# Two compressions' first layer as plain fp32 on four column groups, in a reordered mixing stage

## The diff under test

Three things. (1) `cmp1` no longer uses split slabs: its products read `raw` in plain fp32, one product per chunk in place of three. The 16 chunks are dealt to four groups of 32 output columns, each summed in its own 32 partitions. The windows' inputs are padded from 30 to 32 columns and no longer split. The slab's slot in the ring is given back when TensorE is through, and no split is done for it (`LOC` counts the split slabs). (2) The output of the layer is copied out without the GELU; `cmpt` multiplies by a matrix `fold` that sums the four groups while it turns, and the GELU is applied behind it. (3) The steps of the stage have another order: `cmp1 k` stands before `proj sq1`, `cmp1 v` before the fourth scores, and the selected branch's second tile of tokens comes before its first.

```diff
-          ("xpe", "k"), ("proj", 0, "nq1"), ("rope", 0, "sq0"), ("xpe", "v"), ("proj", 0, "sq1")]
-    scores, turned, weighted = in_rounds(0, [(a, t) for a in ("slc", "win", "swa") for t in range(NT)])
+          ("xpe", "k"), ("proj", 0, "nq1"), ("rope", 0, "sq0"), ("xpe", "v"), ("cmp1", "k")]
+    scores, turned, weighted = in_rounds(0, [("slc", 1), ("slc", 0)] + [(a, t) for a in ("win", "swa") for t in range(NT)])
     gate = [[("gate", n)] for n in range(8)]
-    S += [("rope", 0, "nq1"), ("cmp1", "k")] + scores[0] + [("rope", 0, "sq1"), ("cmp1", "v")] + scores[1] + turned[0]
-    S += gate[0] + [("cmpt", "k")] + scores[2] + weighted[0] + turned[1]
-    S += gate[1] + [("cmp2", "k"), ("cmpt", "v")] + scores[3] + weighted[1] + turned[2]
-    S += gate[2] + [("cmp2", "v"), ("rope", 0, "kc")] + scores[4] + weighted[2] + turned[3]
-    S += gate[3] + [("cs", 0)] + scores[5] + weighted[3] + turned[4]
+    S += scores[0] + [("proj", 0, "sq1"), ("rope", 0, "nq1"), ("cmpt", "k")] + scores[1] + [("rope", 0, "sq1")] + turned[0]
+    S += gate[0] + [("cmp2", "k")] + scores[2] + weighted[0] + turned[1]
+    S += gate[1] + [("cmp1", "v"), ("rope", 0, "kc")] + scores[3] + weighted[1] + turned[2]
+    S += gate[2] + [("cmpt", "v")] + scores[4] + weighted[2] + turned[3]
+    S += gate[3] + [("cmp2", "v"), ("cs", 0)] + scores[5] + weighted[3] + turned[4]
...
+            _split[0] += key[0] != "cmp1"
+            LOC.append(_split[0])
...
-            if s >= RING:
-                sp.wait_ge(lo_ready, s - RING + 1)
+            if s >= RING and slabs[s - RING][0] == "cmp1":
+                sp.wait_ge(slab_done, s - RING + 1)
+            elif s >= RING:
+                sp.wait_ge(lo_ready, LOC[s - RING])
...
             def split(s, it=0, free=True):
 
+                if slabs[s][0] == "cmp1":
+                    return
...
                     pb = await_bank(act, st)
-                    nc.scalar.activation(cmp_h[:, v, :], pb[0:2 * NCMP, 0:T], ACT.Gelu_apprx_tanh).then_inc(freed(st), 1)
+                    nc.scalar.activation(cmp_h[:, v, :], pb[:, 0:T], ACT.Copy).then_inc(freed(st), 1)
...
-                    pe.wait_ge(xpel_ready, v + 1)
+                    pe.wait_ge(xpe_ready, v + 1)
                     for half in range(2):
                         s = SL[st + (half,)]
-                        weights(s)
+                        pe.wait_ge(raw_ready[s % RING], RAWC[s])
                         for i in range(8):
-                            c = (8 * half + i) * 30
-                            mm = group(pb[0:2 * NCMP, 0:256], 1, lambda k, lo: (xpe_lo if lo else xpe_hi)[:, v, c:c + 30],
-                                       lambda k, lo: w(s, lo)[:, i * 256:i * 256 + 256], first=(half == 0 and i == 0),
-                                       last=(half == 1 and i == 7))
+                            r = slice(32 * (i % 4), 32 * (i % 4) + 32)
+                            mm = MM(pb[r, 0:256], xpe[v][:, 256 * half + 32 * i:256 * half + 32 * i + 32], raw[:, s % RING, i * 256:i * 256 + 256],
+                                    start=(half == 0 and i < 4), stop=(half == 1 and i >= 4), skip_group_check=True)
                         mm.then_inc(slab_done, 1)
...
                     for m in range(2):
-                        mm = nc.tensor.transpose(pb[:, m * P:m * P + 2 * NCMP], cmp_h[:, v, m * P:m * P + P], ident[0:2 * NCMP, 0:2 * NCMP])
+                        mm = MM(pb[:, m * P:m * P + 32], cmp_h[:, v, m * P:m * P + P], con("fold"), start=True, stop=True, skip_group_check=True)
```

More of the change, by code:

```diff
@@ L50 @@
 NGAIN = _at
-CONST1 = [("ident", 128), ("perm64", 128), ("perm32", 128), ("perm96", 128), ("inv64", 1), ("blk", 8),
+CONST1 = [("ident", 128), ("perm64", 128), ("perm32", 128), ("perm96", 128), ("inv64", 1), ("blk", 8), ("fold", 32),
           ("causal", 256), ("cmp_vis", 256), ("cos_a", 256), ("sin_a", 256), ("band", 256), ("cmp_mask", 256)]
@@ L102, in constants @@
     put("blk", (rows[:, None] // CP == np.arange(8)[None, :]).astype(np.float32))
+    put("fold", (rows[:, None] % 32 == np.arange(32)[None, :]).astype(np.float32))
     q, k = np.arange(P)[:, None], np.arange(P)[None, :]
@@ L288, in two_blocks @@
         kcR = sb("kcR", [P, 2, CP])
-        xpe_hi, xpe_lo = hid_hi[:, 0:2, 0:480], hid_lo[:, 0:2, 0:480]
         scr = sb("scr", [P, 9728])
@@ L325, in two_blocks @@
         rgt = sb("rgt", [P, 2, T])
-        cmp_h = rgt[0:2 * NCMP, :, :]
+        cmp_h = rgt
         o_tmp = turn_s
@@ L332, in two_blocks @@
         x2 = wflat[:, 0:1024].rearrange("p (v g t) -> p v g t", v=2, g=2)[:, :, :, :]
-        xpe = wflat[:, 1024:1024 + 480]
+        xpe = [wflat[:, at:at + 512] for at in (1024, 0)]
         vblk = wflat[:, 1536:2048]
@@ L380, in two_blocks @@
         negm_ready, pv_done, o_free = sem("negm_ready"), sem("pv_done"), sem("o_free")
-        xpe_ready, xpeh_ready, xpel_ready = sem("xpe_ready"), sem("xpeh_ready"), sem("xpel_ready")
+        xpe_ready = sem("xpe_ready")
         cs_ready, cexp_ready, cp_ready = sem("cs_ready"), sem("cexp_ready"), sem("cp_ready")
@@ L399, in two_blocks @@
         RAWC, _fill = [], [0] * RING
+        LOC, SPLITS, _split = [], [], [0]
         def slab(key, loads=1):
             s = len(slabs)
+            _split[0] += key[0] != "cmp1"
+            LOC.append(_split[0])
+            if key[0] != "cmp1":
+                SPLITS.append(s)
             SL[key] = s
@@ L672, in wh @@
         def wh(s):
-            return w_hi[:, s % SPLIT, :]
+            return w_hi[:, (LOC[s] - 1) % SPLIT, :]
         def wl(s):
-            return w_lo[:, s % SPLIT, :]
+            return w_lo[:, (LOC[s] - 1) % SPLIT, :]
         def halves(ap):
@@ L828, in body @@
                     step = kinds
-                    sp.wait_ge(lo_ready, n - RING + 1 + BODY * it)
+                    sp.wait_ge(lo_ready, LOC[n - RING] + BODY * it)
                     view = (cols if kind in ("g", "u", "f") else rows)(kind, f)
@@ L991, in split @@
             def split(s, it=0, free=True):
+                if slabs[s][0] == "cmp1":
+                    return
                 act.wait_ge(raw_ready[s % RING], RAWC[s] + 16 * (BODY // RING) * it)
                 if free:
-                    act.wait_ge(slab_done, s - SPLIT + 1 + BODY * it)
+                    act.wait_ge(slab_done, SPLITS[LOC[s] - 1 - SPLIT] + 1 + BODY * it)
                 n = width(s)
                 c0 = 1024 if s < RING else 0
-                nc.scalar.activation(w_hi[:, s % SPLIT, c0:n], raw[:, s % RING, c0:n], ACT.Copy).then_inc(hi_ready, 1)
+                nc.scalar.activation(wh(s)[:, c0:n], raw[:, s % RING, c0:n], ACT.Copy).then_inc(hi_ready, 1)
             def split_first_half(s):
@@ L1237, in _ @@
                         nc.scalar.activation(vm[:, t, :], pb[:, :], ACT.Copy, scale=rcol[:, 0, 1, t:t + 1]).then_inc(freed(key), 1)
[L1238 to L1241, removed]
                 elif kind == "cmp1":
@@ L1251, in _ @@
                     for m in range(2):
-                        src = pb[:, m * P:m * P + 2 * NCMP].rearrange("p (g c) -> p g c", g=2)
+                        src = pb[:, m * P:m * P + 32].rearrange("p (g c) -> p g c", g=2)[:, :, 0:NCMP]
                         if st[1] == "k":
-                            last = nc.scalar.activation(gkT[:, m, :, 0:NCMP], src, ACT.Copy)
+                            last = nc.scalar.activation(gkT[:, m, :, 0:NCMP], src, ACT.Gelu_apprx_tanh)
                         else:
-                            last = nc.scalar.activation(gvT[:, m, :, :, 0:NCMP], src.unsqueeze(2).to_broadcast([P, 2, 4, NCMP]), ACT.Copy)
+                            last = nc.scalar.activation(gvT[:, m, :, :, 0:NCMP], src.unsqueeze(2).to_broadcast([P, 2, 4, NCMP]), ACT.Gelu_apprx_tanh)
                     last.then_inc(freed(st), 1)
@@ L1352, in split @@
             def split(s, it=0):
-                dve.wait_ge(hi_ready, s + 1 + BODY * it)
+                if slabs[s][0] == "cmp1":
+                    return
+                dve.wait_ge(hi_ready, LOC[s] + BODY * it)
                 n = width(s)
                 c0 = 1024 if s < RING else 0
-                V.tensor_tensor(w_lo[:, s % SPLIT, c0:n], raw[:, s % RING, c0:n], w_hi[:, s % SPLIT, c0:n].bitcast(f32),
+                V.tensor_tensor(wl(s)[:, c0:n], raw[:, s % RING, c0:n], wh(s)[:, c0:n].bitcast(f32),
                                 ALU.subtract).then_inc(lo_ready, 1)
@@ L1663, in _ @@
                     if v:
-                        dve.wait_ge(xpel_ready, v)
+                        dve.wait_ge(xpe_ready, v)
                     pe0 = GROW["cmp_pe_" + st[1]]
-                    out_v = xpe.rearrange("p (a b g c) -> p a b g c", a=2, b=8, g=2)
+                    out_v = xpe[v].rearrange("p (a b g c) -> p a b g c", a=2, b=8, g=2)
+                    V.memset(out_v[:, :, :, :, NCMP:CP], 0.0)
                     for g in range(2):
@@ L1669, in _ @@
```

(12 more changed lines are left out.)

## The computation

```python
# blocks: 15 windows of 32 tokens, each 64 wide, for 2 groups; i is the layer
hidden = gelu_tanh((blocks + cmp_pe).reshape(..., 32 * 64) @ cmp_w1)   # 2048 -> 256
k_cmp  = hidden @ cmp_w2                                               # 256 -> 64
```

## Where the time went without the edit

| what | value |
|---|---|
| device time, median of 3 (lowest, highest) | 1281.95 us (1279.13, 1282.4) |
| the profiled execution: its own time | not listed apart from the three |
| the profiled execution: span, first to last instruction | 1277.6 us |
| TensorE matmul busy (PE) | 1252.2 us, 98% |
| VectorE busy (DVE) | 810.5 us, 63% |
| ScalarE busy (ACT) | 613.4 us, 48% |
| slabs split by ScalarE and by VectorE | 198 each |
| granted TensorE clock, mean | 0.999 |
| 16 DMA engines' share, main queue | 52.3% |

### Its profile

The page is one execution under the profiler, slowest core; times in us unless marked ns, Lnnn a source line. Parts: engine busy times, 40 slices in busy tenths (PEclk is TensorE's granted clock), DMA queues, the critical chain, the costliest instruction groups (busy, mean ns, idle before and its releaser), DMA issues. The chain is left out here.

```text
span 1277.6 us, 21605 instructions
## 1 busy us (share of the span) xinstructions
PE 1252.2 (98%) x8858; PEld 1151.6 (90%) x8858; DVE 810.5 (63%) x965; ACT 613.4 (48%) x836; POOL 86.5 (7%) x73
## 2 busy tenths in 40 slices
PE   8999999999999999999999999999999999999997
PEld 7999999989898999999998889999999978999996
DVE  5665556676866655556798756555459976655554
ACT  5443436473436443435744554444465364544443
POOL 0000001100000000001432000000014210000000
PEclk9999999999999999999999999999999999999999
DMA  9565666463236565556535056655644334565560
GB/s 284 191 208 195 195 161 165 156 199 101 98 108 206 178 194 188 190 175 187 166 108 165 16 179 201 196 177 187 189 134 149 91 131 148 166 197 175 187 197 33
DMA packets 181461, 209.94 MB, mean 164 GB/s; under 512 B 32537, under 2 KB 158097, under 8 KB 181265
## 3 DMA queue, kind: packets, MB, share of 16 engines
q1 hardware_dynamic: 180944, 208.52, 52.3%
q10 hardware_dynamic: 448, 0.46, 0.1%
HBM read 207.92 MB, written 1.05 MB: 164 GB/s over the span
## 5 line engine op out<-in xcount | busy, mean ns | idle before, releaser
L1357 DVE TENSOR_TENSOR w_lo<-raw,w_hi 128x2048 fp32r<-128x2048 f32 (+2 forms) x198 | 441.7, 2234 | 271.1 <-ACT w_hi L998 270.7
L998 ACT ACTIVATE w_hi<-raw 128x2048 fp32r<-128x2048 f32 (+2 forms) x198 | 367.8, 1861 | 234.6 <-PE bank L1879 215.6
L1879 PE MATMUL bank<-n_hi,w_hi 128*128 128x256 f32 (+1 forms) x1600 | 455.5, 285 | 1.2 <-DVE w_lo L1357 1.2
L1879 PE MATMUL bank<-n_hi,w_lo 128*128 128x256 f32 (+1 forms) x1600 | 452.5, 283 | 0.0
L1879 PE MATMUL bank<-n_lo,w_hi 128*128 128x256 f32 (+1 forms) x1600 | 452.5, 283 | 0.0
L1879 PEld LDWEIGHTS bank<-n_hi,w_hi 128*128 128x128 f32 (+1 forms) x1600 | 305.1, 191 | 5.1 <-DVE w_lo L1357 2.1
L1879 PEld LDWEIGHTS bank<-n_lo,w_hi 128*128 128x128 f32 (+1 forms) x1600 | 305.2, 191 | 2.3 <-issue 0.5
L1879 PEld LDWEIGHTS bank<-n_hi,w_lo 128*128 128x128 f32 (+1 forms) x1600 | 305.1, 191 | 0.0
L1879 PE MATMUL bank<-w_hi,hid_hi 128*128 128x512 f32 (+1 forms) x472 | 182.3, 386 | 1.3 <-DVE hid_lo L1430 1.1
L1879 PE MATMUL bank<-w_lo,hid_hi 128*128 128x512 f32 (+1 forms) x472 | 180.6, 383 | 0.0
L1879 PE MATMUL bank<-w_hi,hid_lo 128*128 128x512 f32 (+1 forms) x472 | 180.2, 382 | 0.0
(11 more groups left out here) (259 smaller groups left out, 1527.6 us busy)
## 6 DMA issues: line engine op xcount, KB each, us to landing
raw<-in_w_ff_dram SPq DMA_DIRECT2D x64, 1024.0 KB, 5.3
raw<-in_w_in_dram SPq DMA_DIRECT2D x31, 1024.0 KB, 5.4
raw<-in_ffn_down_dram SPq DMA_DIRECT2D x22, 1024.0 KB, 5.0
raw<-in_ffn_up_dram SPq DMA_DIRECT2D x21, 1024.0 KB, 5.3
raw<-in_ffn_gate_dram SPq DMA_DIRECT2D x20, 1024.0 KB, 5.4
raw<-in_w_out_dram SPq DMA_DIRECT2D x12, 1024.0 KB, 5.2
raw<-in_w_uq_dram SPq DMA_DIRECT2D x8, 576.0 KB, 4.1
raw<-in_w_in_dram SPq DMA_DIRECT2D x12, 256.0 KB, 4.0
```

Of the source, the lines that this page charges most:

```text
L998: nc.scalar.activation(w_hi[:, s % SPLIT, c0:n], raw[:, s % RING, c0:n], ACT.Copy).then_inc(hi_ready, 1)
L1357: V.tensor_tensor(w_lo[:, s % SPLIT, c0:n], raw[:, s % RING, c0:n], w_hi[:, s % SPLIT, c0:n].bitcast(f32), ALU.subtract).then_inc(lo_ready, 1)
L1879: mm = MM(out, stat(k, a), mov(k, b), start=(first and k == 0 and n == 0), stop=(last and k == K - 1 and n == 2), skip_group_check=True)
```

## Forecast, written ahead of the run

It took TensorE, issuing without a gap, as the stage's limit: 7.5 us saved in two layers against 10 us of stands, a little worse than even. It predicted 1283.5 us, range 1274.5 to 1290.

## On the chip

Change in run time: +0.6%.

The changed kernel takes 1288.3 us (median; 1286.53 to 1290.91), the kernel before took 1280.76 us in the runs beside it: ratio 1.006, 95% interval 1.0042 to 1.0077. The change makes the kernel 0.6% slower, about 7.5 us.

What follows compares the result with a forecast made beforehand.

Steps and rivals of the forecast that it cites:

- The case that the prediction leaned to: Projections and layers: 7.5 us saved, stands of 10 us from the order, a little worse than even; chance of slower 0.35.
- threefold overlap: Compression layers: column groups overlap about threefold, as row groups were taken to, so a layer costs about 1.8 us.
- sixteen products: Plain fp32 products on four row groups: 1.08 us instead of about 3.4 us one after another, two records per product.
- The strongest way to a slower end: Compression layers: column groups do not overlap, each layer takes 6.9 us, stands remain, about 1291 us; no chance given.
- some 6 us before the second scores: TensorE idles some 6 us until nq1's late rotation is summed, at about 266 us.
- 2 us for sq1's slab: At sq1's projection: its slab's split comes late and costs TensorE some 2 us.
- 2 us at the v layer: Before the fifth scores: the same block of ScalarE and VectorE at the v layer costs about 2 us.
- Stands of 10 us against 7.5 us saved: Whole stage: TensorE's idle time of 10 us against 7.5 us saved by both layers, each uncertain by 4.
- The held slot: First layer: an unsplit slab keeps its slot until TensorE reads it, so ScalarE and VectorE wait for the first gate's slab.

## Looking back

### Why the prediction was right, and what it left out

The case that the prediction leaned to, a saving given back through the order of the work, was right in direction and mechanism. The forecast was a loss of about 2 us, the measured one is 7.5. That 1288.3 us lies inside the range of 1274.5 to 1290 us owes something to its width: only 1.7 us were left to its upper end.

**The main cause.** Plain fp32 saves TensorE 7.3 us (two layers of about 5.5 us became two of 1.87), but in the new order the splits of slabs still to come stand, in the program order of ScalarE and VectorE, ahead of what TensorE needs next. It stands 9.7 us for it and then works at half clock. Moving those splits alone, with layer, ring and order kept, left one stand of 1.44 us and brought the kernel to 1274.77 us, 0.43% below the kernel before and some 13 us below the changed one. Neither half of the change had a gain to give without that: the order alone cost 0.64% (1288.78 us), the layer alone changed nothing (1280.88 us, ratio 1.0007).

**Column groups in plain fp32 overlap about fourfold.** The prediction took a threefold overlap from plain fp32 products on four row groups and put a layer at 1.8 us. It took 1.87 us, but the match is luck. The "sixteen products" that took 1.08 us were sixteen records of eight products, two to a product (the new layer's sixteen products stand as 32). Eight in 1.08 us make 2.2 us for sixteen, and threefold overlap makes 2.3 us of 6.9, not 1.8. What the layer has is more overlap than was taken: sixteen products of about 0.43 us each would take 6.9 us one after another, so 3.7 of them overlap. The strongest way to a slower end, no overlap, did not happen; by the prediction's own terms (10 us of stands, layers of 6.9 us) it would end at some 1295 us, not at 1291. The Trainium skill, page "TensorE: Matmul & The Clock Gate", section "Part 3: Packing small matmuls — row/col tiling", gives 2.38 times for three column groups; this trace agrees in kind, with 3.7 for four.

**The stands were foreseen nearly to size.** Predicted were some 6 us before the second scores, with a start at about 266 us, 2 us for sq1's slab and 2 us at the v layer: 10 us. Measured were 5.39 (start at 267.12), 1.84 and 2.49: 9.72 us. Only the place of the third was wrong: not the fifth scores stand but the third gate's projection. TensorE's output goes to four banks in turn, and the bank that it needs still holds the v layer's output. With the fourth gate's split moved behind it, that stand went and the kernel took 1283.1 us, some 5 us less than the changed one.

**What failed is a term left out of the sum: the clock.** "Stands of 10 us against 7.5 us saved" counts a stand as idle time alone. Behind the stands the granted clock was 0.5 for 3.4, 3.99 and 3.4 us of work. With the 5.39 us stand filled with products of zeros, the stretch behind it went at full clock, and the work from the second scores to the second layer of k took 8.97 us in place of 10.85, which shows a loss of 1.9 us. For the other two it is an estimate: a projection's products start 0.21 us apart there and 0.12 us apart at full clock, so of 3.4 us some 1.5 are lost. Together that is 4.9 us, and the sum of the stage is -7.3 + 9.7 - 0.6 (the stands of before) + 4.9 = +6.7 us. The profiles agree: VectorE reads the fourth gate's product at 308.26 us before and at 315.31 after, 7.05 us later, of which 0.28 us were there before the changed steps began. The Trainium skill, page "TensorE: Matmul & The Clock Gate", section "Part 1: The HAM clock gate (the "warmup" mystery)", gives 1.2 GHz as the idle state and 2.4 GHz as the busy one; the rows at 0.50 and 1.00 agree. The first of the three stretches gives nothing back if it is mended, since a stand follows it: in the run with the fourth gate's split moved, where that stretch went at full clock, the next stands came to 6.83 us in place of 5.39.

**The held slot, or the place of the splits?** The forecast blamed the held slot first: ScalarE prepares the first gate's slab at the layer's step and idles 4.93 us until it has landed, since TensorE held its slot. The runs show that the place of the splits decides. With slots held as before and only the splits moved, the DMA queue stood as long (2 GB/s from 240 to 250 us), yet the long stand was gone but for 1.44 us. With the old layer in the new order no slot was held and no engine waited for a DMA, yet the second scores began as late as in the changed kernel, 20.2 us after the start of the last rotation's product; TensorE stood only 3.46 us there because the old layer keeps it 3.6 us longer. Common to both is the chain of maxima, exponentials and the next gate's split before the rotation. What delays the maxima themselves differs (there two splits in a row on VectorE, here the wait for the slab), so the held slot's own share in the 5.39 us stays open. What each of the moved splits at the k layer is worth by itself was not tried.

**What stays open.** In the profiled execution of the changed kernel, the slowest of its four, the clock also fell in code that the change does not touch (granted 0.66 from 710 to 715 us and 0.50 from 1050 to 1056 us), and its span lies 11.3 us above that of before instead of 7. The kernel with the moved look-ahead shows weaker falls in the same parts (0.73 from 700 to 705 us, 0.72 from 1035 to 1040 us), the kernel before none. Why they come in one execution and not in another was not tried.

### What to carry to other kernels

When a product leaves a shared pipeline of loads and splits, ask for each engine that walks the same list of steps what it now does before the thing that the busiest engine wants next: a look-ahead of "two slabs" means something else once some slabs are not split and keep their slot until they are used. Put work for later behind what is wanted now; here that alone was worth some 13 us. And price a stand of TensorE as its idle time plus what the work behind it loses at half clock, unless another stand follows.

### What the runs showed of the hardware that was not expected

- Plain fp32 products on four column groups of 32 overlap 3.7-fold, where threefold had been taken: 16 products of 256 columns, from two slabs, in 1.87 us, with their weights loaded beside them.
- A stand of 1.84 us before sq1's projection was followed by half clock in one execution (granted 0.52 from 254 to 256 us) and not in another (1.00); one of 1.78 us, before the same projection with the old layer (1.00 from 256 to 258 us), and one of 1.44 us were not followed by any.
